# One decoder block on one core: sixteen projection quads take a wider matmul form, and the opening is put in another order

## The chip, the cores and the metric

The kernel runs on one core of one Trainium2 chip. The metric is the device time of one execution in microseconds, and the time of before is the median of three runs. One further execution was profiled; all rows below are from it. PE is the matmul engine (TensorE), PEld its weight loads, DVE is VectorE, ACT is ScalarE, POOL is GpSimd and SP is the engine that issues the loads.

## The reference, cut to what matters

Input and memory are 256 tokens of 2048 features each, in float32. Shortened, the block computes:

```
h     = rmsnorm(x, g_pre_mix)
proj  = h @ w_in          # nq 1024, nkv 1536, gates 24, rq, rk, rv, rg, mq 1024, bg 6144
mkv   = rmsnorm(mem, g_mem) @ w_mem_kv          # mk 1024, mv 1024
y_a   = sparse attention(nq, nkv, gates, rel_bias)   # compressed, selected, window
y_b   = retention(rq, rk, rv) * silu(rg)
y_c   = softmax(mq mk^T / 16) mv
x     = x + rmsnorm((sum of sigmoid(bg_i) * (y_i @ w_br_i)) @ w_o)
u     = causal_conv3(rmsnorm(x) @ w_up)
out   = x + rmsnorm((gelu(u_gate) * u_val) @ w_down)
```

All operands are float32. Each product is made of three: an operand is split into hi (rounded to a shorter float32, type fp32r) and lo (the rest), and hi·hi, hi·lo and lo·hi are added.

## The kernel before, in words

**Quads and chunks.** Each weight matrix is worked in quads: 2048 input rows by 256 output columns, in four chunks of 512 rows (512 KB). A chunk goes through four hands. SP loads it into `wraw[:, c]` (once `lo_done` says that the slot's last use by DVE is over); ACT rounds it into `whi[:, c]` (`hi`, L589, once `pe_done` says that PE has left the slot); DVE makes `wlo[:, c] = wraw - whi` (`lo`, L861); PE multiplies. Quad and chunk have a running number, and each engine works them in this order: `lo(2, 0)` is the first chunk of the third quad. ACT and DVE work one quad ahead of PE (`ahead`).

**Two forms of a chunk.** In `chunk_t` (L1355 to L1364) the result lies by feature: a 128x128 tile of weights is stationary and the 256 tokens move. Per tile there are three matmuls of 256 columns into one half of a bank: whi times activations hi (L1361), whi times activations lo (L1362), wlo times activations hi (L1363), 24 to a chunk. In `chunk_u`, the form of the up projection (L1397 and L1401), hi and lo of the activations lie side by side in `hx`, and one matmul of 512 columns takes both: the left half of a bank gets whi·hi, the right half whi·lo; eight of these are followed by eight of 256 columns for wlo·hi into the left half. ACT copies the right half out (L796), and DVE adds the left half to it (L1269).

**Order of the quads.** mq (0 to 3), mk (4 to 7), mv, nq (four), kv0 (three), mix (seven, of which one, kv 1, is by feature), rqk (four, by feature), and so on to the down projection. Quads by feature are emptied by `by_column` on DVE (L871): one instruction multiplies the bank by a scale and by the row of 1/rms of the tokens.

**The opening.** x arrives with features on the partitions, in four pieces that alternate with the chunks of quad 0. ACT and DVE split each piece (L613, L892) and then the chunk. The squares of x are made on ACT (L606) and added on DVE (`fold`, `fold_rest`, L899 to L904). PE sums them over partitions within quad 1 (`token_sums`, L1526), POOL takes the power -1/2, and behind quad 1 PE spreads the result over the partitions (`rstd_to_rows`, L1533). DVE copies it (L919), and only then empties quad 0, copies the bias rows out (L938, from the matmul L1544), and comes to `lo(2, 0)`. mem goes through the same steps during quads 2 and 3.

**Order on SP.** SP is one list of loads and waits. In front of quad 3's loads it waits for the copied bias rows (`s_rbc`) and stores them to `scratch`; behind quad 3's loads it waits for the end of that store (`s_scr`) and loads `tables` from `scratch` in another layout. The loads of quad 4 (the first of w_mem_kv) stand behind this.

Of the kernel before, what the change touches and what calls it, by code (L numbers as in the profile page):

```python
# [45 lines left out]
STEPS = FF // 512  # L46

# [32 lines left out]
A_MERGED, A_GATE, A_SQ = 0, 8192, 8192  # L80

# [22 lines left out]
DOWN_PAIRS = ((2, 3), (4, 5))  # L104
LAST_BANKS = ((0, 1, 6, 7), (2, 3, 4, 5))
# [30 lines left out]
def build(nc, x, w_in, cmp_w1_k, cmp_w2_k, cmp_w1_v, cmp_w2_v, rel_bias,  # L136
# [3 lines left out]
    with ctx:  # L140
# [9 lines left out]
        m_hi, m_lo = (sb(n, [P, KT, S], F32R) for n in ("m_hi", "m_lo"))  # L150
# [40 lines left out]
        s_half, s_neg, s_pad, s_one = sem("half_const"), sem("masked_row"), sem("pads_zero"), sem("ones")  # L191
# [6 lines left out]

        s_br, s_rbc, s_scr = sem("bias_rows"), sem("bias_row_out"), sem("bias_stored")
# [39 lines left out]

        def squared(c):  # L240

            return arena[:, A_SQ + 1024 * c:A_SQ + 1024 * (c + 1)]
# [78 lines left out]
        def _(sp):  # L321
# [49 lines left out]
            sp.dma_start(wgr[:, :, :], rows(w_in, 0, C_NG, 24, KT)).then_inc(s_wg, 16)  # L371
            sp.dma_start(w2[:, 0], cmp_w2_k[0].rearrange("(k p) n -> p k n", p=P)).then_inc(s_pe2, 16)
            sp.dma_start(w2[:, 1], cmp_w2_v[0].rearrange("(k p) n -> p k n", p=P)).then_inc(s_pe2, 16)
            quad(2, lambda c: rows(w_in, 4 * c, C_MQ + 2 * GW))
            for c in range(4):
                sp.dma_start(arena[:, 4096 + 1024 * c:4096 + 1024 * (c + 1)], l_mem[:, 1024 * c:1024 * (c + 1)]).then_inc(s_mt_in[c], 16)
# [97 lines left out]
        def _(pool):  # L474
            nc.gpsimd.memset(half, -0.5).then_inc(s_half, 1)
            pool.wait_ge(s_half, 1)
            nc.gpsimd.memset(ones, 1.0).then_inc(s_one, 1)
            pool.wait_ge(s_one, 1)
# [87 lines left out]
        def _(act):  # L566
# [49 lines left out]

            act.wait_ge(s_gain, 16)
            for c in range(4):
                tiles_hi(h_hi, 0, c)
                hi(0, c)  # L620
            for c in range(4):
                square(0, c)
                hi(1, c)
            act.wait_ge(s_wg, 16)
            act.wait_ge(s_pad, 3)
            nc.scalar.activation(gates(0), wgr[:, :, :], ACT.Copy).then_inc(s_wgh, 1)
            ahead(1)
            for c in range(4):
                tiles_hi(m_hi, 1, c)
                square(1, c)  # L630
                if c >= 2:
                    ahead(2, (2 * (c - 2), 2 * (c - 2) + 1))
            act.wait_ge(s_gtt, 1)
            nc.scalar.activation(sig[:, :, :], ps[7][:, 256:304].rearrange("p (t n) -> p t n", t=TT), ACT.Tanh, scale=0.5).then_inc(s_gt, 1)
            ahead(3)
            plain(Q0["mk"], 4)


            with act.Fori(0, 2) as i:
                for j in range(2):  # L640
# [7 lines left out]
                    ahead(q)  # L648
                    act.wait_ge(m_o, m + 2)
                    nc.scalar.activation(m_hi[:, bass.ds(2 * m, 2), :], bank(6), ACT.Copy).then_inc(m_h, 1)  # L650
            ahead(Q0["kv0"])
            ahead(Q0["kv0"] + 1)
# [3 lines left out]
            ahead(Q0["kv0"] + 2)  # L656
            for m, part in enumerate(MIX):
                q = Q0["mix"] + m
                ahead(q, (0,))
# [179 lines left out]
        def _(dve):  # L839
# [34 lines left out]

            def by_row(q, b, dst, chunks=(0, 1, 2)):
# [60 lines left out]
            by_column(0, 0, arena[:, A_MQ:A_MQ + 512], 0, 1.0 / math.sqrt(MD), (), late=())  # L936
            dve.wait_ge(s_br, 1)
            V.tensor_copy(work[:, W_ROW:W_ROW + REL], ps[4][:, 0:REL]).then_inc(s_rbc, 1)  # L938
# [952 lines left out]
```

## Time and profile before

| | us |
|---|---|
| median of three runs | 1728.15 (1727.6 to 1729.83) |
| the profiled execution, its own time | 1727.3 |
| its span in the trace | 1725.1 |
| PE busy | 1701.1 |
| DVE busy | 1096.6 |
| ACT busy | 818.3 |

The span leaves out 2.2 us around the instructions. The duration given for a matmul is longer than the distance to the next one, since they overlap: the pace is read from the distance between starts.

### The profile page before, as it was taken

The numbers are of one execution on the slowest core, as the hardware profiler recorded it, in microseconds if no ns is written. First come the engines' busy times: TensorE is split into PE (matmuls) and PEld (weight loads), VectorE is DVE, ScalarE is ACT, GpSimd is POOL, SyncE is SP. The second block draws the span as 40 slices with busy tenths as digits, with TensorE's granted clock in tenths as the row PEclk, the third lists the DMA queues.
The fourth block names the chain that finished last, engine by engine and source line by source line (L and its number), as shares of the span: only waits on it lengthen the run. The fifth ranks groups of instructions, "written<-read, shape, count | busy, mean of one in ns | idle before, by whom it ended". The sixth has DMA issues, their size and how long they took to land.

```text
span 1725.1 us, 26360 instructions
## 1 busy us (share of the span) xinstructions
PE 1701.1 (99%) x9590; PEld 1493.8 (87%) x9590; DVE 1096.6 (64%) x1444; ACT 818.3 (47%) x1103; POOL 48.9 (3%) x51
## 2 busy tenths in 40 slices
PE   7999999999999999999999999999999999999997
PEld 6998999999888888888888888888888888888886
DVE  6645567666575554554565677676776676676777
ACT  7433345444434444444444565454454455454453
POOL 1000000000040000000000000000000000000000
PEclk9999999999999999999999999999999999999999
DMA  9756478444655666666557465656665665656654
GB/s 298 225 187 183 135 221 253 143 125 144 209 169 171 196 195 195 218 194 192 189 182 242 161 190 189 195 187 190 190 191 186 193 194 185 194 187 191 195 181 137
DMA packets 245992, 327.79 MB, mean 190 GB/s; under 512 B 12907, under 2 KB 167308, under 8 KB 245388
## 3 DMA queue, kind: packets, MB, share of 16 engines
q1 hardware_dynamic: 245900, 326.47, 61.0%
q8 instruction: 70, 1.15, 0.3%
q14 instruction: 22, 0.18, 0.0%
HBM read 321.71 MB, written 3.67 MB: 189 GB/s over the span
## 4 chain that ended last, share of the span: by engine, by line
PE 97%; DVE 1%; issue 1%; DMA 1%; ACT 0%; POOLq 0%; POOL 0%; DVEq 0%; SPq 0%; ACTq 0%
PE bank L1397 18%; PE bank L1387 15%; PE bank L1388 15%; PE bank L1389 15%; PE bank L1401 10%; PE bank L1361 5%; PE bank L1363 4%; PE bank L1362 4%; PE bank L1374 1%; PE bank L1376 1%; PE bank L1375 1%; PE bank L1642 0%; PE bank L1643 0%; PE bank L1680 0%; PE bank L1659 0%
## 5 line engine op out<-in xcount | busy, mean ns | idle before, releaser
L861 DVE TENSOR_TENSOR wlo<-wraw,whi 128x1024 fp32r<-128x1024 f32 x580 | 710.8, 1232 | 454.1 <-ACT whi L589 452.0
L589 ACT ACTIVATE whi<-wraw 128x1024 fp32r<-128x1024 f32 x580 | 612.6, 1059 | 689.7 <-PE bank L1389 386.5
L1397 PE MATMUL bank<-hx,whi 128*128 128x512 f32 x1376 | 344.5, 392 | 0.0
L1397 PEld LDWEIGHTS bank<-hx,whi 128*128 128x128 f32 x1376 | 248.0, 189 | 44.9
L1401 PEld LDWEIGHTS bank<-hx,wlo 128*128 128x128 f32 x1376 | 187.7, 190 | 13.4
L1401 PE MATMUL bank<-hx,wlo 128*128 128x256 f32 x1376 | 191.9, 282 | 0.0
L1387 PE MATMUL bank<-whi,hx 128*128 128x512 f32 x448 | 175.7, 392 | 0.0
L1389 PE MATMUL bank<-whi,hx 128*128 128x512 f32 x448 | 174.4, 389 | 0.0
L1388 PE MATMUL bank<-wlo,hx 128*128 128x512 f32 x448 | 174.3, 389 | 0.0
L1361 PE MATMUL bank<-hx,whi 128*128 128x256 f32 x512 | 147.8, 289 | 12.5 <-DVE wlo L861 12.5
L1387 PE MATMUL bank<-whi,r_hi 128*128 128x512 f32 x384 | 149.8, 390 | 0.0
L1388 PE MATMUL bank<-wlo,r_hi 128*128 128x512 f32 x384 | 149.5, 389 | 0.0
L1389 PE MATMUL bank<-whi,r_lo 128*128 128x512 f32 x384 | 149.4, 389 | 0.0
L1363 PE MATMUL bank<-hx,wlo 128*128 128x256 f32 x512 | 145.4, 284 | 0.0
L1362 PE MATMUL bank<-hx,whi 128*128 128x256 f32 x512 | 145.3, 284 | 0.0
L1387 PE MATMUL bank<-whi,m_hi 128*128 128x512 f32 x296 | 115.3, 389 | 0.0
L1389 PE MATMUL bank<-whi,m_lo 128*128 128x512 f32 x296 | 115.2, 389 | 0.0
L1388 PE MATMUL bank<-wlo,m_hi 128*128 128x512 f32 x296 | 115.2, 389 | 0.0
L1361 PEld LDWEIGHTS bank<-hx,whi 128*128 128x128 f32 x512 | 98.8, 193 | 13.6 <-issue 10.8
L1389 PEld LDWEIGHTS bank<-whi,hx 128*128 128x128 f32 x448 | 84.1, 188 | 17.6
L1387 PEld LDWEIGHTS bank<-whi,hx 128*128 128x128 f32 x448 | 84.1, 188 | 17.4
L1388 PEld LDWEIGHTS bank<-wlo,hx 128*128 128x128 f32 x448 | 84.1, 188 | 17.2
(258 smaller groups left out, 2135.2 us busy)
## 6 DMA issues: line engine op xcount, KB each, us to landing
wraw<-in_w_in SPq DMA_DIRECT2D x200, 512.0 KB, 3.7
wraw<-in_w_up SPq DMA_DIRECT2D x176, 512.0 KB, 4.3
wraw<-in_w_down SPq DMA_DIRECT2D x88, 512.0 KB, 4.2
wraw<-in_w_mem_kv SPq DMA_DIRECT2D x32, 512.0 KB, 3.7
wraw<-in_w_o SPq DMA_DIRECT2D x32, 512.0 KB, 4.4
wraw<-in_w_br_mem SPq DMA_DIRECT2D x16, 512.0 KB, 4.3
wraw<-in_w_br_nsa SPq DMA_DIRECT2D x16, 512.0 KB, 4.5
wraw<-in_w_br_ret SPq DMA_DIRECT2D x16, 512.0 KB, 4.3
```

What stands on the lines that cost most here:

```text
L589: nc.scalar.activation(whi[:, c], wraw[:, c], ACT.Copy).then_inc(hi_done, 1)
L861: V.tensor_tensor(wlo[:, c], wraw[:, c], whi[:, c].bitcast(F32), ALU.subtract).then_inc(lo_done, 1)
L1361: T.matmul(o, wh, xh, start=first and k == 0 and t == 0, stop=False, skip_group_check=True)
L1362: T.matmul(o, wh, xl, start=False, stop=False, skip_group_check=True)
L1363: e = T.matmul(o, wl, xh, start=False, stop=last and k == CK - 1, skip_group_check=True)
L1374: T.matmul(o, xh, wh, start=first and k == 0 and t == 0, stop=False, skip_group_check=True)
L1375: T.matmul(o, xh, wl, start=False, stop=False, skip_group_check=True)
L1387: T.matmul(o, xh, vh[:, k, :], start=first and k == 0, stop=False)
L1388: T.matmul(o, xh, vl[:, k, :], start=False, stop=False)
L1389: e = T.matmul(o, xl, vh[:, k, :], start=False, stop=last and k == 1)
L1397: T.matmul(ps[UP_PAIRS[j][t]][:, :], whi[:, c, k, t * P:(t + 1) * P], hx[:, :, k0 + k, :], start=first and k == 0, stop=False, skip_group_ ...
L1401: e = T.matmul(ps[UP_PAIRS[j][t]][:, 0:S], wlo[:, c, k, t * P:(t + 1) * P], hx[:, 0, k0 + k, :], start=False, stop=last and k == CK - 1, s ...
```

## The change

Sixteen quads (mq 0 to 3, mk 4 to 7, nq four, kv0 three, kv 1 of mix) go from `chunk_t` to a new `chunk_d`, which is `chunk_u` with freely chosen banks and activations. `m_hi` and `m_lo` become two halves of one tensor `mx`. Each such quad has one bank per weight tile (`MEM_PAIRS`, `KEY_PAIRS`). ACT copies the two right halves to `small_part` (`small`), DVE adds the left halves (two instructions of 256 columns) and multiplies in place (`by_column_wide`). The fourth piece of squares goes into `tables`, since `small_part` takes its place.

In the opening: PE runs 20 matmuls of 512 columns on ones in `whi[:, 3]` ahead of quad 0 (`SPARE`); ACT does a one-column activation ahead of everything; the constant `eye` is loaded behind quad 1's chunks; the loads of gate columns, quad 2 and mem move ahead of smaller ones; quad 3's loads move ahead of the wait for `s_rbc`; the load of `tables` waits for `s_fold` 2 too; the bias matmul runs behind quad 2, not ahead of it, and DVE copies its result behind the emptying of quad 2; the gate columns' bank is 2, not 7.

```diff
+SPARE = 20
+MEM_PAIRS = ((0, 5), (1, 6), (4, 7))
+KEY_PAIRS = ((0, 5), (1, 7))
 # SP
             for c in range(4):
                 sp.dma_start(... l_x ...); sp.dma_start(wraw[:, c], rows(w_in, 4 * c, C_MQ)).then_inc(loaded[c], 16)
+            quad(1, lambda c: rows(w_in, 4 * c, C_MQ + GW))
             sp.dma_start(eye[:, :], c_eye[:, :]).then_inc(s_eye, 16)
-            quad(1, lambda c: rows(w_in, 4 * c, C_MQ + GW))
+            sp.dma_start(wgr[:, :, :], rows(w_in, 0, C_NG, 24, KT)).then_inc(s_wg, 16)
+            quad(2, lambda c: rows(w_in, 4 * c, C_MQ + 2 * GW))
...
+            quad(3, lambda c: rows(w_in, 4 * c, C_MQ + 3 * GW))
             sp.wait_ge(s_rbc, 1)
             sp.dma_start(bass.AP(scratch.tensor, ...), work[:, W_ROW:W_ROW + REL]...).then_inc(s_scr, 16)
-            quad(3, lambda c: rows(w_in, 4 * c, C_MQ + 3 * GW))
             sp.wait_ge(s_scr, 16)
+            sp.wait_ge(s_fold, 2)
             sp.dma_start(tables[:, :]..., bass.AP(scratch.tensor, ...)).then_inc(s_tab, 16)
             loop(Q0["mk"], 2, 2, cols(w_mem_kv[:, :, :], 0))
 # POOL
+            nc.gpsimd.memset(whi[:, 3].rearrange("p k n -> p (k n)")[:, 0:640].bitcast(F32), 1.0).then_inc(s_one, 1)
 # ACT
+            def small(q, n, pair):
+                act.wait_ge(pe_done, 4 * q + 4)
+                if not (isinstance(n, int) and n == 0):
+                    act.wait_ge(s_big, n)
+                for u in range(2):
+                    e = nc.scalar.activation(small_part(n)[:, S * u:S * (u + 1)], bank(pair[u], 1), ACT.Copy)
+                e.then_inc(s_small, 1)
+            act.wait_ge(s_half, 1)
+            nc.scalar.activation(st[:, 61:62], half, ACT.Copy)
 # DVE
+            def by_column_wide(q, b, n, pair, dst, r=0, scale=1.0, chunks=(0, 1, 2), late=(3,)):
+                ahead(q, chunks)
+                dve.wait_ge(s_small, n + 1)
+                for u in range(2):
+                    e = V.tensor_tensor(dst[:, S * u:S * (u + 1)], bank(pair[u], 0), small_part(n)[:, S * u:S * (u + 1)], ALU.add)
+                e.then_inc(s_big, 1)
+                dve.wait_ge(s_big, n + 1)
+                both = dst.rearrange("p (u s) -> p u s", u=2)
+                V.scalar_tensor_tensor(both, both, scale, rstd_rows(r)..., ALU.mult, ALU.mult).then_inc(evac[b], 1)
+                ahead(q, late)
             rows_out(0)
-            by_column(0, 0, ..., (), late=())
-            dve.wait_ge(s_br, 1)
-            V.tensor_copy(work[:, W_ROW:W_ROW + REL], ps[4][:, 0:REL]).then_inc(s_rbc, 1)
-            by_column(1, 1, ..., (0, 1, 2))
+            by_column_wide(0, 0, 0, MEM_PAIRS[0], ..., (), ())
+            by_column_wide(1, 1, 1, MEM_PAIRS[1], ...)
             for c in range(4):
                 tiles_lo(m_hi, m_lo, 1, c)
...
             fold_rest()
-            by_column(2, 0, ..., 5, ())
+            by_column_wide(2, 0, 2, MEM_PAIRS[2], ..., (), ())
+            dve.wait_ge(s_br, 1)
+            V.tensor_copy(work[:, W_ROW:W_ROW + REL], ps[3][:, 0:REL]).then_inc(s_rbc, 1)
             dve.wait_ge(s_gp, 1)
             V.tensor_tensor(work[0:48, W_SIG:W_SIG + S], ..., ALU.mult).then_inc(s_gc, 1)
 # PE
+            def chunk_d(q, c, pair, x2, k0, first, last):
+                pe.wait_ge(lo_done, 4 * q + (c + 1))
+                for k in range(CK):
+                    for u in range(2):
+                        T.matmul(ps[pair[u]][:, :], whi[:, c, k, u * P:(u + 1) * P], x2[:, :, k0 + k, :], ...)
+                for k in range(CK):
+                    for u in range(2):
+                        e = T.matmul(ps[pair[u]][:, 0:S], wlo[:, c, k, u * P:(u + 1) * P], x2[:, 0, k0 + k, :], ...)
+                e.then_inc(pe_done, 1)
+            pe.wait_ge(s_one, 1)
+            for n in range(SPARE):
+                e = T.matmul(ps[3][:, :], flat_ones[:, 512:640], flat_ones[:, 0:512], start=True, stop=True)
+            e.then_inc(s_spare, 1)
-            quad(chunk_t, 0, 0, 0, H, tiles_ready=(s_trl, 0))
-            quad(chunk_t, 1, 1, 0, H, {1: lambda: token_sums(0), 3: lambda: rstd_to_rows(0)})
+            quad_d(0, 0, MEM_PAIRS[0], 0, hx, tiles_ready=(s_trl, 0))
+            quad_d(1, 1, MEM_PAIRS[1], 0, hx, {1: lambda: token_sums(0), 3: lambda: rstd_to_rows(0)})
+            quad_d(2, 0, MEM_PAIRS[2], 0, hx)
+            pe.wait_ge(evac[0], 1)
             (bias matmul, L1544, now into ps[3])
-            quad(chunk_t, 2, 5, 0, H)
             (gate columns, L1551 and L1552, now into ps[2])
-            quad(chunk_t, 3, 6, 0, H, {1: gates_to_tokens, 2: lambda: token_sums(1)})
+            quad_d(3, 1, MEM_PAIRS[1], 1, hx, {1: gates_to_tokens, 2: memory_sums})
```

## Rows read from the trace of the kernel before

**Rows 1.** The page: busy time in us by engine (share of the span), instructions.
```profile
PE 1701.1 (99%) x9590; PEld 1493.8 (87%) x9590; DVE 1096.6 (64%) x1444; ACT 818.3 (47%) x1103; POOL 48.9 (3%) x51
```
**Rows 2.** Waits of PE over the span: total us, times, longest us.
```profile
PE bank L1361 <- DVE wlo L861: 12.5, 2, 10.5
```
**Rows 3.** Timeline of PE, up projection: start, us, engine, line, op, operands, count.
```profile
1101.68 2.00 PE L1397 MATMUL bank<-hx,whi 128*128 128x512 f32 x8
...
1104.47 2.00 PE L1397 MATMUL bank<-hx,whi 128*128 128x512 f32 x8
```
**Rows 4.** Timeline of PE, the start of quad 0.
```profile
10.47 0.55 PE L1361 MATMUL bank<-hx,whi 128*128 128x256 f32 x1 [10.47 <-DVE wlo L861]
...
12.96 0.41 PE L1363 MATMUL bank<-hx,wlo 128*128 128x256 f32 x1
13.17 0.33 PE L1361 MATMUL bank<-hx,whi 128*128 128x256 f32 x1
...
13.46 0.28 PE L1363 MATMUL bank<-hx,wlo 128*128 128x256 f32 x1
13.58 0.28 PE L1361 MATMUL bank<-hx,whi 128*128 128x256 f32 x1
```
**Rows 5.** Timeline of PE, from the end of quad 1 to quad 4.
```profile
35.24 0.61 PE L1533 MATMUL bank<-work 128*128 128x128 f32 x4
35.78 0.91 PE L1544 MATMUL bank<-work 33*128 33x384 f32 x2
38.69 0.39 PE L1361 MATMUL bank<-hx,whi 128*128 128x256 f32 x1 [2.00 <-DVE wlo L861]
...
59.96 0.62 PE L1559 MATMUL bank<-stack,work 48*128 48x24 f32 x4
...
66.86 0.36 PE L1361 MATMUL bank<-m_hi,whi 128*128 128x256 f32 x1
```
**Rows 6.** Timeline of ACT, the opening.
```profile
5.12 1.28 ACT L613 ACT_TABLE_LOAD   x1 [5.12 <-DMA arena<-l_x]
...
8.03 1.04 ACT L589 ACTIVATE whi<-wraw 128x1024 fp32r<-128x1024 f32 x1
...
15.66 1.04 ACT L589 ACTIVATE whi<-wraw 128x1024 fp32r<-128x1024 f32 x1
```
**Rows 7.** Timeline of DVE, opening and up projection.
```profile
27.68 0.42 DVE L904 TENSOR_TENSOR arena<-arena 128x256 f32<-128x256 f32 x1
...
36.96 0.55 DVE L938 COPY work<-bank 128x384 f32<-128x384 f32 x1
...
58.28 0.68 DVE L871 SCALAR_TENSOR_TENSOR arena<-bank,work 128x512 f32<-128x512 f32 x1
...
1108.24 0.76 DVE L1269 TENSOR_TENSOR arena<-bank,arena 128x256 f32<-128x256 f32 x2 [1.25 <-ACT arena L796]
```
**Rows 8.** Timeline of SP's queue, 30 to 70 us.
```profile
37.53 0.38 SPq L380 DMA_DIRECT2D bias_rows<-work  x1
...
44.25 1.64 SPq L384 DMA_DIRECT2D tables<-bias_rows  x1
51.23 18.30 SPq L338 DMA_DIRECT2D wraw<-in_w_mem_kv  x7
```
**Rows 9.** Issues at 1.66, at 37.53 and past 64 us: KB, us to landing.
```profile
wraw<-in_w_in SPq DMA_DIRECT2D x1, 512.0 KB, 5.3
...
bias_rows<-work SPq DMA_DIRECT2D x1, 1536.0 KB, 6.7
...
wraw<-in_w_mem_kv SPq DMA_DIRECT2D x1, 512.0 KB, 3.6
```
**Rows 10.** Windows: us, busy by engine, PEclk (granted clock), DMA share, GB/s.
```profile
46.00:48.00 2.00, 2.00 (x19) 2.00 (x18) 1.97 (x4) 0.88 (x1) 0.00 (x0) 1.00 1.09 370
...
1716.00:1718.00 2.00, 0.74 (x4) 1.00 0.00 0
1718.00:1720.00 2.00, 0.00 (x0) 0.98 0.00 0
```

More of the change, by code:

```diff
@@ L632, in _ @@
                     ahead(2, (2 * (c - 2), 2 * (c - 2) + 1))
+            small(2, 2, MEM_PAIRS[2])
             act.wait_ge(s_gtt, 1)
-            nc.scalar.activation(sig[:, :, :], ps[7][:, 256:304].rearrange("p (t n) -> p t n", t=TT), ACT.Tanh, scale=0.5).then_inc(s_gt, 1)
-            ahead(3)
-            plain(Q0["mk"], 4)
+            nc.scalar.activation(sig[:, :, :], ps[2][:, 256:304].rearrange("p (t n) -> p t n", t=TT), ACT.Tanh, scale=0.5).then_inc(s_gt, 1)
+            for n in range(3, 8):
+                ahead(n, (0, 1, 2))
+                small(n, n, MEM_PAIRS[n % 2])
+                ahead(n, (3,))
+            plain(Q0["mv"], 2)
             with act.Fori(0, 2) as i:
@@ L647, in _, with ahead_and_small @@
                     e.then_inc(m_ex, 1)
-                    ahead(q)
+                    ahead(q, (0, 1, 2))
+                    small(q, 2 * i + (j + 8), KEY_PAIRS[j])
+                    ahead(q, (3,))
                     act.wait_ge(m_o, m + 2)
                     nc.scalar.activation(m_hi[:, bass.ds(2 * m, 2), :], bank(6), ACT.Copy).then_inc(m_h, 1)
-            ahead(Q0["kv0"])
-            ahead(Q0["kv0"] + 1)
+            def ahead_and_small(q, n, pair):
+                ahead(q, (0, 1, 2))
+                small(q, n, pair)
+                ahead(q, (3,))
+            for n in range(2):
+                ahead_and_small(Q0["kv0"] + n, 12 + n, KEY_PAIRS[n])
             for n in range(2):
@@ L655, in _ @@
                 nc.scalar.activation(blocks(n, 0), wblocks(n), ACT.Copy).then_inc(s_bkh, 1)
-            ahead(Q0["kv0"] + 2)
+            ahead_and_small(Q0["kv0"] + 2, 14, KEY_PAIRS[0])
             for m, part in enumerate(MIX):
                 q = Q0["mix"] + m
+                if part == ("kv", 1):
+                    ahead_and_small(q, 15, KEY_PAIRS[0])
+                    continue
                 ahead(q, (0,))
@@ L1403, in chunk_u @@
                 e.then_inc(pe_done, 1)
+            def chunk_d(q, c, pair, x2, k0, first, last):
+                pe.wait_ge(lo_done, 4 * q + (c + 1))
+                for k in range(CK):
+                    for u in range(2):
+                        T.matmul(ps[pair[u]][:, :], whi[:, c, k, u * P:(u + 1) * P], x2[:, :, k0 + k, :], start=first and k == 0,
+                                 stop=False, skip_group_check=True)
+                for k in range(CK):
+                    for u in range(2):
+                        e = T.matmul(ps[pair[u]][:, 0:S], wlo[:, c, k, u * P:(u + 1) * P], x2[:, 0, k0 + k, :], start=False,
+                                     stop=last and k == CK - 1, skip_group_check=True)
+                e.then_inc(pe_done, 1)
             def chunk_w_half(q, c, t, pair, hi_, lo_, k0, last):
@@ L1489, in quad, with quad_d @@
                         between[c]()
+            def quad_d(q, b, pair, before, x2, between={}, tiles_ready=None):
+                if -1 in between:
+                    between[-1]()
+                bank_free(b, before)
+                for c in range(4):
+                    if tiles_ready is not None:
+                        pe.wait_ge(tiles_ready[0], tiles_ready[1] + 2 * c + 2)
+                    chunk_d(q, c, pair, x2, 4 * c, c == 0, c == 3)
+                    if c in between:
+                        between[c]()
             def group(q, chunks, i, phase, x_, between={}, tiles_ready=None):
@@ L1600, in output @@
                         e.then_inc(m_o, 1)
-                    quad(chunk_t, q, j, i + G0["nq"] // 2, H, {-1: scores, 2: transposes, 3: output})
+                    quad_d(q, j, KEY_PAIRS[j], i + G0["nq"] // 2, hx, {-1: scores, 2: transposes, 3: output})
             for n in range(3):
-                quad(chunk_t, Q0["kv0"] + n, n % 2, (G0["kv0"] + n) // 2, H)
+                quad_d(Q0["kv0"] + n, n % 2, KEY_PAIRS[n % 2], (G0["kv0"] + n) // 2, hx)
             def hidden():
```

73 lines of the change are left out of this document (46 added, 27 removed).

## The prediction

> **What bounds the kernel now.** I read the page first: PE is busy 1701.1 us, 99% of the span, while DVE and ACT are at 64% and 47% [rows 1]. Then the waits of PE: within quads 0 to 4 it waits for data twice, 12.5 us in all, of which 10.5 are the very start [rows 2]; the other is the 2.00 us ahead of quad 2 [rows 5]. From there to the output projection PE runs matmul behind matmul. So a faster chunk is worth its full gain wherever the data stay ahead, and a late chunk costs its full delay, since no slack behind it takes it back. Two questions follow: what the new form saves, and whether the re-ordered opening still brings each chunk in time.
>
> **The new form.** A chunk of the wide form starts every 1104.47 - 1101.68 = 2.79 us [rows 3]. In the present form a matmul of 256 columns starts every 0.12 us at full clock (13.46 to 13.58) [rows 4], 24 to a chunk: 2.88 us. The gain is 0.09 us a chunk, 0.36 us a quad, 5.8 us over 16 quads, and 4.3 us over the 12 behind the opening (mk, nq, kv0, kv 1). Split up: eight wide ones take 2.79 - 8 x 0.12 = 1.83 us, 229 ns each against 2 x 120; 11 ns are saved per pair. The range of this term is 4.0 to 4.6, by how the starts round. Mk's activations `mx` lie as `hx` does, so I take the same pace.
>
> The Trainium skill, TensorE: Matmul & The Clock Gate, section Back-to-back issue gap, gives N/2.4 + 2.5 ns between isolated matmuls at full clock, so merging two of 256 columns would save only the fixed 2.5 ns, 1.0 us over these 12 quads. The trace here has 11 ns between the two ways; the row decides.
>
> ACT's two extra copies and DVE's two extra adds cost PE nothing behind the opening: both engines are far from full [rows 1], the two adds take 0.76 us in the up projection, where PE keeps its 2.79 us [rows 3, 7], and a quad lasts 11.16 us. If that cover failed, each quad would lose up to these 0.76 us: 9 us over 12 quads.
>
> **The opening, to the end of quad 1.** Today ACT waits for x at 5.12 and then loads its table for 1.28 us [rows 6]. The one-column activation moves this ahead of the landing. Then ACT could round chunk 0 some 1.3 us sooner, but that chunk lands at 1.66 + 5.3 = 6.96 [rows 9], so it is rounded at 7.0, not 8.03. PE follows 10.47 - 8.03 = 2.44 us after that start [rows 4, 6]: 9.45, a gain of 1.0. The spare matmuls should have the clock at 2.4 GHz by then; today the first 2.7 us run at 0.21 us a matmul (12.96 to 13.17), which is the lower level, and loses some 1.2 us [rows 4]. But neither gain lasts. x and the chunks land in turn, and the fourth chunk's rounding can hardly come before 15.4, against 15.66 now [rows 6]. From there DVE is busy without a break up to the folded squares, ready at 27.68 + 0.42 = 28.10 [rows 7]; they come some 0.25 us sooner, at 27.85. PE, faster, is at the token sums at 9.45 + 6 x 2.79 = 26.2, or a little later, and waits for them. Two more chunks (5.6) and 0.35 for the sums themselves: the spreading of 1/rms starts at 33.85, against 35.24 [rows 5]. Gain 1.4 us.
>
> **Quad 1 to quad 2.** From there to quad 2's first matmul it is 38.69 - 35.24 = 3.45 us now [rows 5], all of it one chain on DVE. The bias copy leaves it (0.46 of its 0.55 us, since the next instruction starts shortly before its end), and the two adds with the wait for their own end come in, 0.82 us (0.76 and some 0.06) [rows 7]. So 3.81 us: quad 2 starts at 37.65. Gain left: 1.05 us. What is hidden in this stall today is the bias matmul (starts 35.78) [rows 5]. It now stands behind quad 2, on PE's path, for 0.85 us.
>
> **DVE up to the bias copy.** Behind `lo(2, 0)` DVE works without a break to its emptying of quad 2 at 58.28 [rows 7]. It starts this stretch 1.05 sooner and has one pair of adds more (0.82, quad 1's), so it is at that point at 58.05; the emptying takes 0.6 + 0.82, and the bias copy, which now stands here, 0.55: bias rows at 60.0, gate product at 60.4. PE is through quad 2 at 48.8, bias and gate columns (32 x 0.12) at 53.5, two chunks of quad 3 at 59.1. Then it waits for the gate product until 60.45, where it stood at 59.96 before [rows 5]. Two chunks and the sums later it is ready for quad 4 at 67.0, against 66.86. All that the opening and the first four quads had gained is gone here.
>
> **SP's queue: the new wait.** The bias rows were out at 37.5 and their store was issued at 37.53; now it is issued at 60.05. It is followed, in SP's order, by the wait for its landing, the load of `tables`, and then quad 4's loads. The store took 6.7 us to land [rows 9], the first 2 behind mem; alone I take 6.4 (5.9 to 6.7): 66.45. The load of `tables` holds SP for 1.64 us [rows 8], and quad 4's first chunk, issued at 51.23 today [rows 8], is issued at 68.1. Alone such a load lands in 3.6 us [rows 9], 71.7. But 1 MB of `tables` is in front of it; at 370 GB/s [rows 10] that is 2.9 us and the chunk 1.4, and behind 66.45 with some 2.2 us before the first bytes arrive this makes 72.95. I take 72.9 (71.2 to 73.7). Then 0.1 and the 2.44 us of rounding and remainder: PE starts quad 4 at 75.45 (73.7 to 76.2), 8.6 us later than today's 66.86 (6.9 to 9.3). No later chunk is late: one lands every 1.4 us and PE takes 2.79.
>
> **The clock.** PE stands idle for 8.4 us. At the end of the trace PE stops at 1716.7 and the granted clock goes down just before 1720 [rows 10]; so it will fall in this gap, from 2.4 to 1.2 GHz, and the first 2.8 us or so of quad 4 run at that level as in the opening [rows 4]. That covers about half of the work it would at full clock: 1.3 us more (0 to 2.0). The wait ahead of quad 2 grows to 3.4 us; if the clock falls there too, PE is late for nothing, because the chain on DVE up to the gate product is the longer one.
>
> **Sum.** +8.6 (quad 4 late) +1.3 (clock) -4.3 (12 quads) = +5.6 us on the profiled execution's 1727.3, 1732.9. That execution lies 0.85 below the median of 1728.15; on the median it is 1733.75. I say 1733.5. The terms' bounds give +2.3 to +7.3.
>
> **The rivals.**
> 1. The late loads do not reach PE, and the form pays. For it: today SP's queue has much slack, quad 4's first load is issued 15 us before use, and the scratch store could land while PE still works on quad 3. Against it: the store can't start before DVE has emptied quad 2, and that is after 20 us of DVE work that the change doesn't shorten. Place: SP between `s_rbc` and quad 4; the point from which it decides is quad 4's start at 66.86 + 4.3 = 71.2, before which the kernel is faster. With quad 4 at 67.0 the sum is +0.1 - 4.3: 1724. Chance 0.11, together with all starts below 71.
> 2. The stall is there but smaller, the clock stays up or comes back at once, store and load are as quick as the low ends: +6.9 - 4.3 and a few tenths, 1731. Indistinguishable from no change, which for this kernel is 0.2%, 3.5 us. For it: the landing times are short when the queue is empty. Against: the clock record at the end. Chance 0.19.
> 3. The wide form does not keep 2.79 us beside the attention work, because the copy on ACT and the adds on DVE make the next quad's chunk late in nq, or banks come free too late. The 4.3 go and up to 4 come on top: 1738 to 1742. For it: in nq DVE has a chain with ACT and PE per head. Against: one chunk is always ahead. Chance 0.06.
> The forecast has 0.64 (its own range 1731.7 to 1736).
>
> **How the numbers follow.** Rival 1 is the faster side, 0.11. Rival 2 is no measurable change, 0.19. Forecast and rival 3 are slower, 0.70. The range for 8 in 10 leaves out rival 1, a part of rival 2 and rival 3: 1729 to 1737.
>
> **What would show it.** Right: L1397's form in the quads at 2.79 us a chunk; the first quad's matmul near 9.45 at full clock; a wait at the token sums (about 1.6 us) and at the gate product (about 1.4); the scratch store issued near 60; `tables` issued near 66.5; quad 4's first matmul near 75, behind a wait that ends in a DMA of w_mem_kv, and its first wide matmuls at 0.43 us. From there on the trace should be 4.3 us shorter than before. Wrong: quad 4's loads issued before 60 us, or PE without a gap at 67, would take the forecast down altogether; a chunk of the new form that takes 2.88 us would take away the saving.

## The result, and the profile after

The changed kernel takes 1735.87 us (1735.53 to 1737.84), beside 1727.6 us (1727.08 to 1729.83) for the kernel before on the same chip, five runs each. The ratio is 1.0045, 95% interval 1.0033 to 1.0056: slower by 8 us (the two medians stand 8.27 us apart). 1733.5 was forecast, with 1729 to 1737 as range: the direction and most of the mechanism were right, and the median came 2.4 us above. The profiled execution is the slowest of the five: 1737.84 us, with a span of 1735.6, which is 10.5 over the span before. It is explained first, and then what of it the others don't have.

The page, busy time in us, share of the span and instructions; it answers to [rows 1]:

```profile
PE 1707.3 (98%) x9098; PEld 1474.8 (85%) x9098; DVE 1109.1 (64%) x1476; ACT 828.6 (48%) x1136; POOL 49.8 (3%) x52
```

PE has 492 matmuls fewer and is busy longer: busy time is not work here, since a matmul at the lower clock level lasts longer. More is seen in the waits of PE (us in total, times, longest), which answer to [rows 2]:

```profile
PE bank L1467 <- DVE wlo L906: 12.0, 4, 7.4
...
PE bank L1740 <- DVE wlo L906: 1.8, 2, 1.3
...
PE bank L1609 <- DVE arena L962: 1.5, 1, 1.5
```

Each line is a place. L1609 is the token sums, L1740 the quads of the compression, which had no such entry before, and L1467 is the new form, the longest of its waits being quad 4. The opening in the timeline of PE (start, us, line, operands, count, and in brackets the idle time before and what ended it), which answers to [rows 4, 5]:

```profile
1.58 6.57 PE L1625 MATMUL bank<-whi 128*128 128x512 f32 x20 [1.58 <-POOL whi L490]
9.40 0.47 PE L1467 MATMUL bank<-hx,whi 128*128 128x512 f32 x1 [1.24 <-DVE wlo L906]
...
28.03 0.58 PE L1609 MATMUL bank<-work,arena 128*128 128x1 f32 x4 [1.51 <-DVE arena L962]
...
35.67 0.61 PE L1616 MATMUL bank<-work 128*128 128x128 f32 x4
39.45 3.68 PE L1467 MATMUL bank<-hx,whi 128*128 128x512 f32 x8 [3.17 <-DVE wlo L906]
...
77.04 3.33 PE L1467 MATMUL bank<-mx,whi 128*128 128x512 f32 x7 [7.36 <-DVE wlo L906]
```

The reader is to compare starts. Quad 0 starts 1.07 us sooner than before, quad 2 0.76 later, and quad 4 10.18 later, behind a stall. The first eight matmuls of quad 2 and seven of quad 4 last 3.68 and 3.33 us, where eight at full clock last 2.00 [rows 3]. The windows show why (us; busy time of PE, PEld, DVE, ACT, POOL; granted clock; DMA share; GB/s):

```profile
28.00:29.00 1.00, 0.97 (x6) 0.93 (x7) 0.51 (x2) 0.74 (x1) 0.04 (x1) 1.00 0.76 131
...
30.00:32.00 2.00, 2.00 (x7) 1.62 (x7) 0.26 (x2) 0.00 (x0) 0.00 (x0) 0.50 0.85 173
...
40.00:42.00 2.00, 2.00 (x6) 1.57 (x5) 2.00 (x4) 2.00 (x5) 0.00 (x0) 0.50 0.68 167
...
78.00:80.00 2.00, 2.00 (x6) 1.58 (x5) 1.73 (x3) 2.00 (x4) 0.00 (x0) 0.50 0.82 264
```

The clock fell three times to the lower level, 1.2 GHz: shortly behind the wait at the token sums, in the wait ahead of quad 2, and in the long one ahead of quad 4. SP's queue and the landings of its transfers (KB, us from issue) answer to [rows 8, 9]:

```profile
61.79 0.37 SPq L393 DMA_DIRECT2D bias_rows<-work  x1
67.45 0.36 SPq L397 DMA_DIRECT2D tables<-bias_rows  x1
68.17 26.18 SPq L350 DMA_DIRECT2D wraw<-in_w_mem_kv  x12
```
```profile
bias_rows<-work SPq DMA_DIRECT2D x1, 1536.0 KB, 5.6
tables<-bias_rows SPq DMA_DIRECT2D x1, 1024.0 KB, 5.6
```

And ACT, which answers to [rows 6]. The table load stands ahead of x now; the last line is the first chunk of quad 4, rounded as it lands:

```profile
0.74 1.28 ACT L642 ACT_TABLE_LOAD   x1 [0.74 <-PEq L1979]
...
15.44 1.04 ACT L604 ACTIVATE whi<-wraw 128x1024 fp32r<-128x1024 f32 x1
...
74.58 1.06 ACT L604 ACTIVATE whi<-wraw 128x1024 fp32r<-128x1024 f32 x1 [10.89 <-DMA wraw<-in_w_mem_kv]
```

**A ledger by landmarks.** The same matmul in both traces gives the delay up to there. It is +10.18 at quad 4, +10.38 at the first of mv, +8.21 at the first quad of the compression (253.31 before, 261.52 after), and +10.75 to +10.79 at everything behind it. So four quads of mk gave back the clock's cost only, the four of nq and three of kv0 gained 2.17 us (0.31 each), and then 2.5 us were lost in a place where of PE's own work nothing but kv 1's form was edited. PE there, before and after:

```profile
253.31 0.28 PE L1642 MATMUL bank<-whi,r_hi 128*128 128x256 f32 x1
...
257.03 0.28 PE L1643 MATMUL bank<-wlo,r_hi 128*128 128x256 f32 x1
257.43 0.36 PE L1374 MATMUL bank<-whi,hx 128*128 128x256 f32 x1
```
```profile
261.52 0.28 PE L1740 MATMUL bank<-whi,r_hi 128*128 128x256 f32 x1
...
264.36 0.28 PE L1741 MATMUL bank<-wlo,r_hi 128*128 128x256 f32 x1
265.95 0.39 PE L1740 MATMUL bank<-whi,r_hi 128*128 128x256 f32 x1 [1.32 <-DVE wlo L906]
...
297.06 0.28 PE L1741 MATMUL bank<-wlo,r_lo 128*128 128x256 f32 x1
297.86 0.39 PE L1740 MATMUL bank<-whi,r_lo 128*128 128x256 f32 x1 [0.52 <-DVE wlo L906]
```

At 264.36 it is 1.6 us from one start to the next, and 0.8 at 297.06, where the pace is 0.12 (a bracket leaves out what the matmul before it still ran). The timeline of DVE in the changed kernel, over the first of them:

```profile
259.68 3.69 DVE L906 TENSOR_TENSOR wlo<-wraw,whi 128x1024 fp32r<-128x1024 f32 x3
263.30 0.74 DVE L925 TENSOR_TENSOR arena<-bank,arena 128x256 f32<-128x256 f32 x2
264.07 0.69 DVE L929 SCALAR_TENSOR_TENSOR arena<-arena,work 128x512 f32<-128x512 f32 x1
264.68 2.36 DVE L906 TENSOR_TENSOR wlo<-wraw,whi 128x1024 fp32r<-128x1024 f32 x2
```

Before 259.68 DVE makes the compression blocks (L1058 and L1064) without a break. It has no slack in this stretch, which runs from 251.24 to 267.04 without a pause, and the adds of kv0's last quad (L925) are 0.77 us in the middle of it. DVE also enters it with a shorter lead on PE. Its first instruction on the blocks, before and after:

```profile
244.29 3.75 DVE L1001 TENSOR_TENSOR work<-arena,peT 128x480 f32<-128x480 f32 x4
```
```profile
253.78 3.75 DVE L1058 TENSOR_TENSOR work<-arena,peT 128x480 f32<-128x480 f32 x4
```

From there to PE's first matmul of the compression it was 9.02 us and is 7.75 now. At the second wait DVE is not full: it is idle 1.10 us until ACT has copied kv 1's banks, and only then (295.19) come adds, multiply and the remainder that PE waits for. The kernel before had a gap of its own here, 0.28 us at 257.03, which I had not looked up; it goes back to a load, since ACT rounded that chunk as it landed.

### The profile page after: what moved, and what is told of

It is laid out like the page before. It is cut to its first block, busy times and chain, and to the rows that moved or that the text cites. A ratio compares the mean times of both kernels' runs of the same rounds, so it can differ in the third digit from the quotient of the medians.

```text
span 1735.6 us, 25449 instructions
## 1 busy us (share of the span) xinstructions
PE 1707.3 (98%) x9098; PEld 1474.8 (85%) x9098; DVE 1109.1 (64%) x1476; ACT 828.6 (48%) x1136; POOL 49.8 (3%) x52
## 4 chain that ended last, share of the span: by engine, by line
PE 92%; DVE 4%; DMA 2%; issue 1%; ACT 1%; SPq 0%; POOLq 0%; POOL 0%; DVEq 0%; ACTq 0%
PE bank L1454 18%; PE bank L1444 15%; PE bank L1445 15%; PE bank L1446 15%; PE bank L1458 9%; PE bank L1467 5%; PE bank L1471 3%; DVE wlo L906 2%; PE bank L1431 1%; PE bank L1433 1%; PE bank L1432 1%; PE bank L1418 1%; PE bank L1420 1%; PE bank L1419 1%; DMA arena<-l_x 0%
## 5 line engine op out<-in xcount | busy, mean ns | idle before, releaser
L1454 PE MATMUL bank<-hx,whi 128*128 128x512 f32 x1376 | 344.5, 392 | 0.0
L1454 PEld LDWEIGHTS bank<-hx,whi 128*128 128x128 f32 x1376 | 248.0, 189 | 44.9
L1458 PE MATMUL bank<-hx,wlo 128*128 128x256 f32 x1376 | 191.9, 282 | 0.0
L1444 PE MATMUL bank<-whi,mx 128*128 128x512 f32 x296 | 115.3, 389 | 0.0
L1446 PE MATMUL bank<-whi,mx 128*128 128x512 f32 x296 | 115.2, 389 | 0.0
L1445 PE MATMUL bank<-wlo,mx 128*128 128x512 f32 x296 | 115.2, 389 | 0.0
L1467 PE MATMUL bank<-hx,whi 128*128 128x512 f32 x384 | 100.6, 405 | 4.7 <-DVE wlo L906 4.7
L1467 PEld LDWEIGHTS bank<-hx,whi 128*128 128x128 f32 x384 | 70.8, 193 | 18.9 <-DVE wlo L906 3.4
L1446 PEld LDWEIGHTS bank<-whi,r_lo 128*128 128x128 f32 x384 | 72.1, 188 | 15.1
L1444 PEld LDWEIGHTS bank<-whi,r_hi 128*128 128x128 f32 x384 | 72.1, 188 | 14.6
```

The lines of the kernel that those rows point to most:

```text
L1444: T.matmul(o, xh, vh[:, k, :], start=first and k == 0, stop=False)
L1445: T.matmul(o, xh, vl[:, k, :], start=False, stop=False)
L1446: e = T.matmul(o, xl, vh[:, k, :], start=False, stop=last and k == 1)
L1454: T.matmul(ps[UP_PAIRS[j][t]][:, :], whi[:, c, k, t * P:(t + 1) * P], hx[:, :, k0 + k, :], start=first and k == 0, stop=False, skip_group_ ...
L1458: e = T.matmul(ps[UP_PAIRS[j][t]][:, 0:S], wlo[:, c, k, t * P:(t + 1) * P], hx[:, 0, k0 + k, :], start=False, stop=last and k == CK - 1, s ...
L1467: T.matmul(ps[pair[u]][:, :], whi[:, c, k, u * P:(u + 1) * P], x2[:, :, k0 + k, :], start=first and k == 0, stop=False, skip_group_check=True)
```

## The experiments

All are timed beside the kernel before, on the same chip. "Late delay" is the shift of the output projection's matmuls against the trace before. Rows with the same time of before were timed together, on one chip.

A late delay and a ratio can differ by 2 us and more, since a trace is one execution. The trace before is of one at 1727.3 us, while the executions of that kernel run from 1727.1 to 1731.3, those above 1729.5 with a mean granted clock of 0.997 to 0.998, most of those below 1728.5 with 0.999. So the kernel before has falls of the clock too, in some executions. Of the kernels below, "all moved" was profiled in its longest execution (1724.90), "form alone" too (1729.15); the changed kernel again, fillers and "opening only" in their shortest.

| kernel | median us | before us | ratio (95%) | late delay |
|---|---|---|---|---|
| load order alone | 1728.36 | 1729.91 | 0.9993 (0.9984 to 1.0002) | +1.60 |
| twelve quads narrow | 1737.80 | 1729.91 | 1.0052 (1.0038 to 1.0066) | +10.30 |
| two quads narrow | 1736.22 | 1729.91 | 1.0037 (1.0023 to 1.0051) | +9.40 |
| fillers | 1736.09 | 1729.91 | 1.0040 (1.0026 to 1.0053) | +8.35 |
| all moved | 1723.65 | 1729.43 | 0.9968 (0.9956 to 0.9980) | -1.90 |
| all moved, one spare | 1725.09 | 1729.43 | 0.9977 (0.9968 to 0.9986) | -1.77 |
| form alone | 1727.01 | 1729.43 | 0.9985 (0.9976 to 0.9994) | +2.44 |
| the changed kernel again | 1737.14 | 1729.43 | 1.0046 (1.0033 to 1.0060) | +8.66 |
| opening only | 1726.22 | 1728.18 | 0.9988 (0.9979 to 0.9997) | -1.30 |
| store first | 1723.33 | 1728.18 | 0.9969 (0.9958 to 0.9980) | -3.45 |
| one spare | 1736.86 | 1728.18 | 1.0047 (1.0034 to 1.0061) | +10.0 |

### Load order alone: quad 4's loads ahead of the store's wait

```diff
             quad(3, lambda c: rows(w_in, 4 * c, C_MQ + 3 * GW))
+            quad(Q0["mk"], lambda c: rows(w_mem_kv, 4 * c, 0))
             sp.wait_ge(s_rbc, 1)
...
-            loop(Q0["mk"], 2, 2, cols(w_mem_kv[:, :, :], 0))
+            for n in range(1, 4):
+                quad(Q0["mk"] + n, lambda c: rows(w_mem_kv, 4 * c, n * GW))
```

> One edit to the changed kernel: SP issues the four loads of quad 4 (the first of w_mem_kv) right behind quad 3's, ahead of the wait for the bias rows, the store to scratch, its landing and the load of tables. Theory (SP's order): quad 4 was late only because its loads stood behind store and tables. Its first matmul follows quad 3 near 69.6 us with no gap of 7.6 us, the clock does not fall there (1.6 us), and the median falls by some 9.2 us, from 1735.9 to 1726.7. Rival (DVE's order or the traffic sets quad 4): DVE reaches quad 4's chunks only behind the gate product, or store and tables now make quad 5 late by as much; then at most 2 us are won, 1734.

PE and SP's queue in its trace:

```profile
68.72 1.11 PE L1473 MATMUL bank<-hx,wlo 128*128 128x256 f32 x8
69.80 2.08 PE L1469 MATMUL bank<-mx,whi 128*128 128x512 f32 x8
```
```profile
52.78 6.61 SPq L340 DMA_DIRECT2D wraw<-in_w_mem_kv  x4
61.94 0.37 SPq L394 DMA_DIRECT2D bias_rows<-work  x1
```

Quad 4 follows quad 3 without a gap, the clock stays up there, and the late delay falls from 10.79 to 1.60, by 9.2 us. The median falls by some 9 us too (ratio 0.9993 against 1.0045). That alone turns the loss into no change, and shows the stall ahead of quad 4, with the clock's fall in it, as the main cause. (That the late delay is +1.60 and the ratio is still below 1 is the difference between the trace of before and its median in this row.)

### Twelve quads narrow, and two quads narrow

The first has mk, nq, kv0 and kv 1 in the form of before, the second only kv0's last quad and kv 1, which are emptied while DVE is full:

```diff
-                quad_d(q, j, KEY_PAIRS[j], i + G0["nq"] // 2, hx, {-1: ...})
+                quad(chunk_t, q, j, i + G0["nq"] // 2, H, {-1: ...})
...
-            by_column_wide(Q0["kv0"] + 2, 0, 14, KEY_PAIRS[0], arena[:, A_KS:A_KS + 512])
+            by_column(Q0["kv0"] + 2, 0, arena[:, A_KS:A_KS + 512])
```

> The changed kernel with the 12 quads behind the opening (mk, nq, kv0, kv 1) back in the form of 24 matmuls of 256 columns and emptied by one instruction; opening and quads 0 to 3 as changed. Theory (the wide form gains 4.3 us in these quads, but the two waits of PE within the compression quads, 1.6 and 0.8 us and some smaller ones, 2.9 us in all, come from its longer emptying): those waits go, and the median rises by only 1.4 us, to 1737.3. Rival (those waits come from loads that arrive at another time since the opening): they stay, and the median rises by the full 4.3 us, to 1740.2.

> The changed kernel with only two quads back in the narrow form: the third of kv0 and kv 1, the two that stand right ahead of short compression quads (four chunks in 3.9 us of PE). Theory (copy, two adds and multiply of the wide emptying put DVE's next remainder too late for a quad that PE takes in 3.9 us): both waits go, 2.9 us less, 0.7 us lost by the form, median 1733.7. Rival (DVE is late because the kv0 quads ahead of it, still wide, feed the blocks late): the first wait stays, 1.6 us, and the median is 1735 to 1736.6.

Of the waits of PE, the first line with twelve narrow (quad 4's), and the two at the compression with two narrow; with twelve narrow that stage has none:

```profile
PE bank L1413 <- DVE wlo L901: 7.1, 1, 7.1
```
```profile
PE bank L1428 <- DVE wlo L903: 0.5, 1, 0.5
PE bank L1736 <- DVE wlo L903: 0.2, 1, 0.2
```

With twelve narrow, the waits at the compression are gone (its delay is 10.16 ahead of it and 10.26 behind), and DVE's lead is 9.02 us again. What the twelve wide quads are worth net has to be read from a trace of the changed kernel in which the clock stayed up at the token sums, as it did here: that is its second profile below, with a late delay of 8.66 against 10.30. Quad 4 starts 0.22 sooner there and runs some 0.4 us less at the lower level, which leaves 1.2 to 1.4 us of the 4.3 forecast. My theory for this run held. The medians give 1.0 to 1.2 (1.0052 against 1.0045 and 1.0046, with intervals that overlap).

With two narrow, the second wait goes and the first shrinks but stays, as 0.5 and 0.8 us: 0.9 us are lost over this stage, not 2.5. The lead is 8.09, with kv0's first two quads still wide ahead of the blocks; it is 9.02 in every trace in which all of kv0 is narrow, also where mk and nq are wide. So the emptying of kv0 and kv 1 is the cause, and not PE's earlier arrival through mk and nq. My theory had all of it in the last two quads; its rival, that the kv0 quads ahead of them delay the blocks, was right for what is left.

### Fillers: PE works while it would wait

```diff
+            def filler(count):
+                for _ in range(count):
+                    T.matmul(ps[3][:, :], h_hi[:, 0, 0:P], hx[:, :, 0, :], start=True, stop=True)
...
-            quad_d(1, 1, MEM_PAIRS[1], 0, hx, {1: lambda: token_sums(0), 3: lambda: rstd_to_rows(0)})
+            quad_d(1, 1, MEM_PAIRS[1], 0, hx, {1: filled_sums, 3: lambda: rstd_to_rows(0)})   # 7, then the sums
+            filler(14)
```

> The changed kernel with filler matmuls of 512 columns into an unused bank: 7 ahead of the token sums in quad 1 and 14 between quad 1 and quad 2, places where PE waits for DVE 1.7 and 3.4 us anyway. Theory (the waits let the clock fall, which makes the second half of quad 1 slow in some executions and quad 2 in others or the same): the clock record shows no fall before 70 us, quad 2 starts near 37.7 instead of 39.45, quad 4 1.8 us sooner; the median falls by 0.5 to 2 us and the spread of the executions (1735.5 to 1737.8) shrinks. Rival (the falls are unrelated to these waits, or the fillers push the work behind them back): the falls stay, or quad 2 starts later; no gain or up to 1 us lost.

Windows of its trace, and PE at the gate product:

```profile
28.00:30.00 2.00, 2.00 (x12) 1.74 (x12) 0.82 (x5) 0.14 (x1) 0.71 (x1) 1.00 0.95 282
38.00:40.00 2.00, 2.00 (x10) 1.66 (x11) 2.00 (x3) 2.00 (x5) 0.00 (x0) 1.00 0.75 207
```
```profile
60.52 0.62 PE L1659 MATMUL bank<-stack,work 48*128 48x24 f32 x4 [0.81 <-DVE work L1007]
```

The clock is full up to the stall ahead of quad 4, where it falls as before. Quad 4 starts at 75.21, and the late delay is 2.4 less than in the changed kernel's first profile. But the median shows hardly anything (1.0040 against 1.0045), and the next run tells why. The executions do lie closer together, as expected: over 1.7 us, against 3.0 in the next run.

### The changed kernel again

> The changed kernel once more, unchanged, beside the three above on the same chip. Expected from its first measurement: ratio 1.0045 (1.003 to 1.006) to the kernel before. The clock record of a second profile should show the fall in the wait ahead of quad 4 again; whether it falls at the token sums and ahead of quad 2 may differ.

Its profiled execution took 1735.74 us, the shortest of its five, and near the first median. PE, SP and ACT in it:

```profile
37.76 3.47 PE L1467 MATMUL bank<-hx,whi 128*128 128x512 f32 x8 [3.17 <-DVE wlo L906]
...
75.26 1.62 PE L1467 MATMUL bank<-mx,whi 128*128 128x512 f32 x3 [7.47 <-DVE wlo L906]
```
```profile
60.10 0.37 SPq L393 DMA_DIRECT2D bias_rows<-work  x1
65.75 0.36 SPq L397 DMA_DIRECT2D tables<-bias_rows  x1
66.47 12.20 SPq L350 DMA_DIRECT2D wraw<-in_w_mem_kv  x7
```
```profile
72.80 1.06 ACT L604 ACTIVATE whi<-wraw 128x1024 fp32r<-128x1024 f32 x1 [11.00 <-DMA wraw<-in_w_mem_kv]
```

Here quad 1 ran at full clock to its end, and everything up to quad 4 comes 1.7 us sooner than in the first profile. The fall at the token sums happens in some executions and not in others; it costs 1.7 to 1.8 us when it does, because it stands on the chain through 1/rms, DVE, bias rows and loads. The fall ahead of quad 2 happened in both, and is hidden by that same chain. The late delay is 8.66. The ten executions of this kernel fall into two groups of five, 1735.53 to 1735.87 with a mean clock of 0.995 to 0.996 and 1737.14 to 1738.75 with 0.993 to 0.994, and one of each was profiled; the first median (1735.87) lies in the lower group and the second (1737.14) in the upper.

### Form alone: mk and nq wide in the kernel before

```diff
 # in the kernel before, its opening unchanged
-                quad(chunk_t, Q0["mk"] + n, n % 2, (G0["mk"] + n) // 2, MM, {0: ...})
+                quad_d(Q0["mk"] + n, n % 2, MEM_PAIRS[n % 2], (G0["mk"] + n) // 2, mx, {0: ...})
...
-                    quad(chunk_t, q, j, i + G0["nq"] // 2, H, {-1: ...})
+                    quad_d(q, j, KEY_PAIRS[j], i + G0["nq"] // 2, hx, {-1: ...})
```

> The kernel before with one thing changed: the eight quads of mk and nq in the wide form (a bank per weight tile, copy on ACT, two adds and a multiply on DVE); its opening is kept. Theory (0.36 us a quad and nothing else): 2.9 us faster than before, ratio 0.9983, with the trace shorter by 0.36 us at each of these quads. Rival (the emptying of the wide form costs here too, or the gain needs the other opening): no gain, ratio 1.000 or above.

The ratio is 0.9985 (0.9976 to 0.9994), as expected. But the profiled execution was the longest (1729.15, of 1724.51 to 1729.15) and shows three mishaps that the form is no cause of. In quad 0 the matmuls kept the pace of the lower level until 16.6 us, not 13.2, so that the token sums come 1.51 us later. The clock fell for some 3.4 us behind the wait ahead of quad 2, which exists in the kernel before too and had left it up in that trace: 1.49. And PE waited once at the compression:

```profile
40.00:42.00 2.00, 1.79 (x9) 1.80 (x10) 2.00 (x3) 2.00 (x5) 0.00 (x0) 0.65 1.00 357
```
```profile
259.88 0.35 PE L1410 MATMUL bank<-whi,hx 128*128 128x256 f32 x1 [2.06 <-DVE wlo L885]
```

That chunk's load was issued at 251.95, 1.87 us ahead of PE's first compression matmul as in the kernel before (1.86), and landed 5.4 us later; in six traces with the same distance (1.86 to 1.88) it took 3.4 to 3.8. DVE's lead is 9.02 here. So the load was late by itself, and the form did not expose it. The delay fell by 1.36 us over mk and by 1.13 over nq, 0.34 and 0.28 a quad. With +1.51, +1.49 and the 1.93 lost at the compression that makes the +2.44 of the table.

### All moved, and the same with one spare

From the load order and the fillers (7 and 11) together, with kv0 and kv 1 narrow, and the steps in the opening put back to where their result is wanted: the bias matmul directly behind quad 1's fillers, the bias copy behind DVE's emptying of quad 1, the gate product ahead of `fold_rest`.

```diff
             by_column_wide(1, 1, 1, MEM_PAIRS[1], ...)
+            dve.wait_ge(s_br, 1)
+            V.tensor_copy(work[:, W_ROW:W_ROW + REL], ps[3][:, 0:REL]).then_inc(s_rbc, 1)
...
+            V.tensor_tensor(work[0:48, W_SIG:W_SIG + S], ps[2][0:48, 0:S], rstd_rows(0)[0:48], ALU.mult)...
             fold_rest()
             by_column_wide(2, 0, 2, MEM_PAIRS[2], ..., (), ())
```

> The changed kernel with five edits: quad 4's loads right behind quad 3's; the three kv0 quads and kv 1 narrow; fillers (7 ahead of the token sums, 11 ahead of quad 2); the bias matmul in the wait ahead of quad 2 and DVE's copy of it behind quad 1's emptying; the gate product ahead of the folding of mem's squares. Theory (each lost microsecond has a known place): quad 2 starts near 37.7, there is no wait at the gate product, quad 4 starts near 65 us (66.86 before), no wait in the compression quads, and mk and nq give 8 x 0.36 us: about 4.9 us below the kernel before, ratio 0.997. Rival (the new orders collide: DVE reaches quad 4's first remainder late, or the store to scratch delays quad 4's loads): quad 4 starts at 67 to 69, the ratio is 0.998 to 1.000.

> As e6_all_moved, with 1 spare matmul ahead of quad 0, not 20. Theory (data and DVE set the end of quad 1, not PE's clock): quad 0 runs its first 2.8 to 3.4 us at 1.2 GHz, but PE waits less at the token sums; quad 2 starts at the same time within 0.3 us and the time is the same as e6_all_moved within 0.5 us. Rival (the spares are worth what they save in quad 0): 1.3 to 1.7 us slower than e6_all_moved.

All moved: 1723.65 us, 0.9968 (0.9956 to 0.9980), faster than the kernel before by 5.5 by that ratio. In the windows from 14 us on its clock never falls, and its delay is -3.06 at the compression and -1.90 behind it: 1.1 of the gain is given back in three gaps of 0.5 to 0.7 us, even with kv0 and kv 1 narrow. The lead is that of before, so the emptying is not the cause here; ACT rounds the chunks of this stage as their loads land. This trace is also the longest of its six executions, 1.25 above their median. With one spare the first quad's matmuls run at the lower level (starts at 9.69, eleven in 12.00 to 14.00) and the kernel is 1.4 us slower: my theory (the same within 0.5) was wrong and its rival right. The traces differ by less (0.13), since the one is the longest of six and the other lies at its median. The fillers are the cause: with one spare the token sums start at 29.79 with them and, in the run below, at 28.09 without; with 20 spares it is 27.81 to 28.19 with them and 27.85 to 28.42 without, over the traces. So a late PE pays for the fillers, and an early one runs them in its wait.

### One spare in the changed kernel

```diff
-SPARE = 20
+SPARE = 1
```

> The changed kernel with 1 spare matmul in place of 20, nothing else (no fillers). Theory (PE waits for DVE at the token sums whatever its clock in quad 0): quad 0's first 2.8 to 3.4 us run at 1.2 GHz, the wait at the token sums shrinks from 1.8 us to some 0.3, the end of quad 1 comes at the same time within 0.3 us, and the ratio is 1.0045 as for the changed kernel, or slightly less, if the shorter wait keeps the clock up in quad 1. Rival (the spares save 1.3 us or more): ratio 1.0052 or above.

1736.86 us, 1.0047 (1.0034 to 1.0061): the same as with 20. PE starts quad 0 at the lower clock, comes later to the token sums and so waits less for them, under 0.44 us, and the clock did not fall in quad 1:

```profile
37.99 1.22 PE L1467 MATMUL bank<-hx,whi 128*128 128x512 f32 x2 [3.16 <-DVE wlo L906]
...
75.39 2.05 PE L1467 MATMUL bank<-mx,whi 128*128 128x512 f32 x4 [6.07 <-DVE wlo L906]
```

So the 20 spare matmuls buy nothing in this kernel. What they gain ends at a wait for DVE. In this trace quad 4 starts at a delay of +8.52, about as in the changed kernel's second profile, but the clock then stays at the lower level to some 81.4 us (0.65 in the window 80 to 82), 6 us into the quad and not 3. That accounts for the late delay of +10.0 against 8.66.

### Opening only, and store first

The first is "all moved" with mk and nq narrow as well, so the wide form is left in mq alone. The second is "all moved" with the store put ahead of quad 4's loads, which it can be there, since its rows are ready by 43.3:

```diff
-            quad(Q0["mk"], lambda c: rows(w_mem_kv, 4 * c, 0))
             sp.wait_ge(s_rbc, 1)
             sp.dma_start(bass.AP(scratch.tensor, ...), work[:, W_ROW:W_ROW + REL]...).then_inc(s_scr, 16)
+            quad(Q0["mk"], lambda c: rows(w_mem_kv, 4 * c, 0))
             sp.wait_ge(s_scr, 16)
```

> As e6_all_moved, with the eight quads of mk and nq back in the narrow form: what is left of the change is quads 0 to 3 and the mended opening. Theory (the wide form gains 0.36 us a quad in mk and nq, and the compression quads, which have no slack for DVE and loads, give 0.2 to 1.9 us of it back): 1.0 to 2.7 us slower than e6_all_moved, ratio to the kernel before 0.998; in the trace up to 2.9 us later at the start of the compression quads and less behind them. Rival (the gain is kept in full): 2.9 us slower behind them too. Rival (all of it is given back): no difference.

> As e6_all_moved, with the store of the bias rows ahead of quad 4's loads in SP's order (its wait for landing and the load of tables stay behind them). In e6_all_moved the bias rows are ready near 43.3 us but stored at 58.4, tables are asked for at 67.9, and quad 5's first chunk is late by 0.4 us. Theory: the store goes out near 43.5, tables near 60, quad 5 starts without a gap, 0.4 us faster or the same as e6_all_moved (ratio 0.9966). Rival (the store now holds back quad 4's loads in the queue): quad 4 starts late by 1 us or more.

The new opening, with its stalls removed, is worth 2.0 us by itself (1726.22 against 1728.18). Mk and nq in the wide form bring 2.9 more (1723.33 on the same chip), which is 0.36 for each of the eight quads if nothing of it is the store's new place. SP's queue with the store first:

```profile
42.92 0.45 SPq L393 DMA_DIRECT2D bias_rows<-work  x1
51.32 6.62 SPq L340 DMA_DIRECT2D wraw<-in_w_mem_kv  x4
59.02 0.37 SPq L398 DMA_DIRECT2D tables<-bias_rows  x1
65.31 12.00 SPq L340 DMA_DIRECT2D wraw<-in_w_mem_kv  x7
```

The store's landing is hidden beside the issue of quad 4's loads, quad 5's loads start 3 us sooner than in "all moved", and PE no longer waits for them. The delay is -3.94 ahead of the compression and -3.47 behind it, 1.5 us better than "all moved" in the trace, of which 1.25 is that one's long execution; by ratio the two are alike (0.9969 and 0.9968). This version beats both kernels.

## Why the prediction was right, and where its sum was not

**The opening.** Quad 0 at 9.45, measured 9.40. The fourth rounding not before 15.4, measured 15.44. The wait at the token sums about 1.6, measured 1.5. Each came within 0.1 us or so.

**Quad 1 to quad 2.** Quad 2 at 37.65: 37.76 in the second profile, 39.45 in the first. I saw the danger to the clock in two waits of over 3 us and not in the one of 1.5, which is the one that costs: 1.7 us, in half of the executions, for which the sum has no term. That PE's lower clock behind quad 1 costs nothing held in both.

**SP's queue.** Store issued at 60.05, measured 60.10 (second profile; 61.79 in the first). Landed after 6.4 us forecast, measured 5.65, which is below the bounds of 5.9 to 6.7. The DVE chain ahead of it is right to 0.1: gate product at 59.99 for 0.41 in the second profile, so ready at 60.4 as forecast. PE's wait for it (1.4 forecast) did not come, since PE was itself later, at 60.9, through its lower clock in quad 2; with the fillers, which keep the clock, it came as 1.1. Then two errors met: `tables` held SP for 0.7 us, not 1.64, so that quad 4's first chunk was issued at 66.47, not 68.1; and it was rounded 6.3 us after that, where I had 4.9. With quad 4 at 75.26 against 75.45 the sum of them is right, by luck in its parts. The 1.64 us of `tables` in [rows 8] did not come back in any trace of the new order (0.36 to 0.37); what made that row long is not shown.

**The clock behind the stall.** 1.3 forecast. Over mk the delay grew by 0.04 in the second profile where four wide quads should take 1.4 off: 1.5 us.

**The new form.** 0.36 us a quad forecast, 0.31 in the traces over seven quads (2.17), with 1.84 us for eight wide matmuls (90.31 to 92.15 in the changed kernel) where I had 1.83. 0.31 us a quad over 32 pairs is 9.7 ns a pair. By the formula for isolated matmuls in the Trainium skill, TensorE: Matmul & The Clock Gate, Back-to-back issue gap, 2.5 ns would be saved per merged pair, which is an estimate from its figure; the trace is with the row of the up projection and not with it.

**The step that failed** is the cover: "ACT's two extra copies and DVE's two extra adds cost PE nothing behind the opening: both engines are far from full". DVE is at 64% over the span, but where the compression begins it works for 15.8 us without a break. Ahead of that stage the form had given 3.6 us for eleven quads; behind it 2.4 to 2.5 of that were gone, with the twelfth quad's gain already counted in. Written with the second profile: +8.4 (quad 4) +1.5 (clock) -3.6 (form) +2.4 (compression) = +8.7, against +8.6 +1.3 -4.3 = +5.6. The 3.1 between them are 0.7 of form and 2.4 of cover; "twelve quads narrow" shows it from the other side, since it has neither. Rival 3, at 0.06, named the mechanism but put it in nq, where DVE keeps up (nq gains 0.28 a quad in every trace that has it wide). It was too small a chance for a claim that rested on a mean. Rivals 1 and 2 did not come about.

## What to carry to other kernels

A saving that hands work to another engine holds only where that engine has time left: before it is added up, go through every later stage with its own windows for the engine that takes over the extra work, and look for gaps of a few tenths in the present trace, which mark where there is no slack. When a producer is moved later, follow its result through each queue that waits for it in order; here a 0.5 us copy, moved by 22 us, cost 9 us through one issuing engine, while the loads behind it had no need of it. And spare or faster work ahead of a wait on another engine's chain is worth nothing (20 spare matmuls), unless the wait is filled with work that runs in any case: with the fillers in it, the same 20 were worth 1.4 us.

## What the runs showed of the hardware

- The granted clock can fall to the lower level behind a short wait in dense work, and does so in some executions only. Behind the wait at the token sums (1.5 us by the bracket) it fell in three profiles (the changed kernel's first, load order alone, two narrow) and stayed up in two (its second, twelve narrow). Behind the one ahead of quad 2 (3.2 us) it was at the lower level in all six that had it without fillers. Behind 2.0 us at the same place it fell in "form alone" and not in the kernel before.
- Matmuls on data at hand, put into such a wait, kept it up: in "all moved", "all moved, one spare", "opening only" and "store first" the windows from 14 to 80 us all show it full.
- The record of the granted clock does not show the opening: with one spare it reads 1.00 from 9 us on, while the matmuls of quad 0 start at the lower level's pace until 13.0. There the distance between starts has to be read.
- In the stall ahead of quad 4 the clock stood full in the window 70.00 to 73.00 and at half in 74.00 to 76.00, before the first matmul at 77.04: such a stall is paid for twice.
- A matmul of 512 columns starts every 0.43 us at the lower level and every 0.23 at the full one.
- A store of 1.5 MB, waited for, and the load of 1 MB behind it take 5.6 us each in the changed kernel, where nothing else is in the queue at the store, 11.3 us for the round trip, while a 512 KB load behind that 1 MB lands 6.4 us after its issue, against 3.6 alone [rows 9].
